# A three-layer transformer stack on one core: the first stage in another order, six low halves on GpSimd, and the gated MLP's first tap on ScalarE

## What was changed

The first stage's angle loads are issued first, with the small columns of the constants in a transfer of their own, and the angles are reduced before the first low half; TensorE runs 30 matmuls on zeros before the first data. The index keys and index weights are one product of 72 rows ahead of iq; the weights are then transposed, where they were a product per half of the tokens. v's unit stands between the fourth and fifth block of index scores, the keys' rotation after the top-k on VectorE, q's third unit before the first pair of heads and its fourth after it. The swapped keys are copied by ScalarE. The low halves of units 5 to 10 (q's last three, the output product's first three) are made by GpSimd, once the index sums are done. In the gated MLP ScalarE makes the first tap with its bias, and VectorE the other two. The declarations of new tensors and semaphores are left out here.

```diff
--- before.py
+++ after.py
@@ -23,6 +23,7 @@
 UT = 16
 UW = UT * P
 AHEAD = 3
+POOL_LOWS = range(5, 11)
 NEG = -1.0e30
 TAKEN = -3.0e38
 TOPK = min(256, S // 4)
...
@@ -84,13 +85,14 @@
             add(name + "_mean")
         add(name + "_sq"); add(name + "_rstd")
 
-    units("iq", 2); add("ik"); add("iw"); add("rope", 0); add("rope", 1); add("rope", 2)
-    units("k", 1); units("v", 1); add("rope", 3)
-    for i in range(6):
+    add("ik"); units("iq", 2); add("iw"); add("rope", 0); add("rope", 1); add("rope", 2)
+    units("k", 1)
+    for i in range(4):
         add("idx", i)
-    units("q", 4)
-    add("rope", 4); add("rope", 5)
-    for p in range(8):
+    units("v", 1); add("idx", 4); add("idx", 5); add("rope", 3)
+    add("q", 0, "q"); add("rope", 4); add("q", 1, "q"); add("rope", 5); add("q", 2, "q")
+    add("scores", 0, banks=2); add("q", 3, "q")
+    for p in range(1, 8):
         if p in (2, 4):
             add("rope", 5 + p // 2)
         add("scores", p, banks=2)
...
@@ -329,7 +332,10 @@
 
         def low_ready(eng, u, g=None):
 
-            eng.wait_ge(lo_ready, per(u + 1, g, RING))
+            if u in POOL_LOWS:
+                eng.wait_ge(pool_lo_ready, u - POOL_LOWS[0] + 1)
+            else:
+                eng.wait_ge(lo_ready, per(u + 1 - (len(POOL_LOWS) if u > POOL_LOWS[0] else 0), g, RING))
 
         def evacuated(eng, j, g=None):
 
...
@@ -412,6 +418,14 @@
                 sp.wait_ge(normed, NORMED["post_ffn"] + c + 1)
                 sp.dma_start(out_d[:, 2 * c:2 * c + 2, :], h[:, 2 * c:2 * c + 2, :]).then_inc(out_stored, 16)
             sp.wait_ge(out_stored, 64)
+
+        @block.gpsimd
+        def _(pool):
+
+            pool.wait_ge(idx_acc, 6)
+            for u in POOL_LOWS:
+                pool.wait_ge(hi_ready, u + 1)
+                nc.gpsimd.tensor_tensor(wlo[u % RING][:], raw[u % RING][:], whi[u % RING][:].bitcast(f32), ALU.subtract).then_inc(pool_lo_ready, 1)
 
         @block.tensor
         def _(pe):
...
@@ -639,17 +653,21 @@
                             last = mm(o[64 * e:64 * e + 64, at + q0:at + S], w, t, start=b == at == 0, stop=b == 1 and at == S)
                 last.then_inc(a_pv_psum, 1)
 
-            ups("iq", "x")
-            pe.wait_ge(consts_loaded, 16)
+            pe.wait_ge(dve_step, 1)
+            for _ in range(30):
+                mm(att[0][:, 0:P], zsum[:, 0:P], zsum[:, 0:P], start=True, stop=True)
+            pe.wait_ge(x_loaded, 16)
             pe.wait_ge(narrow_a_loaded, 16)
             o = bank(JOB["ik", 0])
             for k in range(DB):
-                last = mm(o[:, 0, :], narrow_a[:, k, 0:P], h[:, k, :], start=k == 0, stop=k == DB - 1)
+                last = mm(o[0:72, 0, :], narrow_a[:, k, 64:136], h[:, k, :], start=k == 0, stop=k == DB - 1)
             last.then_inc(job_done, 1)
+            ups("iq", "x")
+            pe.wait_ge(consts_loaded, 16)
+            pe.wait_ge(iw_rows, 1)
             o = bank(JOB["iw", 0])
             for t in range(2):
-                for k in range(DB):
-                    last = mm(o[:, t, 0:8], h[:, k, t * P:(t + 1) * P], narrow_a[:, k, P:P + 8], start=k == 0, stop=k == DB - 1)
+                last = nc.tensor.transpose(o[:, t, 0:8], iwT[64:72, t * P:(t + 1) * P], ident[64:72, 64:72])
             last.then_inc(job_done, 1)
 
             def rope(r, raw_jobs, src):
...
@@ -660,14 +678,14 @@
                 n = src.shape[1]
                 mm(o[:, 0:n, :], const("perm"), src, start=True, stop=True).then_inc(job_done, 1)
 
-            rope(0, [JOB["iq", 0]], iqT[:, 0:2, :])
-            rope(1, [JOB["iq", 1]], iqT[:, 2:4, :])
-            rope(2, [JOB["ik", 0]], ikT[:])
+            rope(0, [JOB["ik", 0]], ikT[:])
+            rope(1, [JOB["iq", 0]], iqT[:, 0:2, :])
+            rope(2, [JOB["iq", 1]], iqT[:, 2:4, :])
             ups("k")
-            unit_tok(U0["v"], JOB["v", 0])
-            rope(3, [JOB["k", 0]], kT[:])
             pe.wait_ge(roped, 3)
             for i in range(6):
+                if i == 4:
+                    unit_tok(U0["v"], JOB["v", 0])
                 o = bank(JOB["idx", i])
                 t, heads = (0, range(i, 8, 2)) if i < 2 else (1, [(0, 2), (4, 6), (1, 3), (5, 7)][i - 2])
                 w = P * (t + 1)
...
@@ -675,13 +693,16 @@
                     r = slice(64 * (hd % 2), 64 * (hd % 2) + 64)
                     last = mm(o[:].rearrange("p a s -> p (a s)")[:, n * w:(n + 1) * w], iqT[r, hd // 2, t * P:(t + 1) * P], ikT[r, 0, 0:w], start=True, stop=True)
                 last.then_inc(job_done, 1)
-            ups("q")
-            for i in range(2):
-                rope(4 + i, [JOB["q", i]], qT[:, 2 * i:2 * i + 2, :])
+            rope(3, [JOB["k", 0]], kT[:])
+            for i in range(3):
+                unit_up(U0["q"] + i, JOB["q", i])
+                if i < 2:
+                    rope(4 + i, [JOB["q", i]], qT[:, 2 * i:2 * i + 2, :])
             pe.wait_ge(kswapped, 2)
             evacuated(pe, JOB["v", 0])
-            keep_warm(14)
             for s in range(8 + 2):
+                if s == 1:
+                    unit_up(U0["q"] + 3, JOB["q", 3])
                 if s in (2, 4):
                     i = 1 + s // 2
                     rope(4 + i, [JOB["q", i]], qT[:, 2 * i:2 * i + 2, :])
...
@@ -1046,34 +1067,47 @@
                     att_result(u0 + s - 3)
 
 
+            act.dma_start(posi[:], pos_d.partition_broadcast(P)).then_inc(pos_loaded, 16)
+            act.dma_start(consts[:, CC["inv"]:], const_d[:, CC["inv"]:]).then_inc(cols_loaded, 16)
+            act.dma_start(narrow_a[:], narrow_a_d).then_inc(narrow_a_loaded, 16)
             act.wait_ge(dve_step, 1)
             chain.link(f(dev[:], zsum[:, 0:8], ACT.Copy))
             high_part(0)
-            act.dma_start(posi[:], pos_d.partition_broadcast(P)).then_inc(pos_loaded, 16)
-            act.dma_start(consts[:], const_d).then_inc(consts_loaded, 16)
+            act.dma_start(consts[:, 0:CC["inv"]], const_d[:, 0:CC["inv"]]).then_inc(consts_loaded, 16)
             split("x", h, lambda c: act.wait_ge(x_loaded, 16))
-            act.dma_start(narrow_a[:], narrow_a_d).then_inc(narrow_a_loaded, 16)
+            high_part(1)
             act.dma_start(vec[:], vec_d).then_inc(vec_loaded, 16)
-            for u in range(1, AHEAD):
-                high_part(u)
-            act.wait_ge(reduced, 2)
-            f(sinT[:], sinT[:], ACT.Sin).then_inc(trig, 1)
-            f(cosT[:], cosT[:], ACT.Sin).then_inc(trig, 1)
-            for i in range(2):
-                copy("iq", i, two(iqT, i))
             j = JOB["ik", 0]
             filled(act, j)
-            f(ikT[:, 0, :], lin[j % RING][:, 0, :], ACT.Copy).then_inc(evac[j % RING], 1)
+            f(iwT[64:72, :], lin[j % RING][64:72, 0, :], ACT.Copy).then_inc(iw_rows, 1)
+            for r in (0, 64):
+                last = f(ikT[r:r + 64, 0, :], lin[j % RING][0:64, 0, :], ACT.Copy)
+            last.then_inc(evac[j % RING], 1)
+            act.wait_ge(reduced, 1)
+            f(sinT[:], sinT[:], ACT.Sin).then_inc(trig, 1)
+            act.wait_ge(reduced, 2)
+            f(cosT[:], cosT[:], ACT.Sin).then_inc(trig, 1)
+            high_part(2)
+            for i in range(2):
+                copy("iq", i, two(iqT, i))
+            j = JOB["iw", 0]
+            filled(act, j)
+            f(iw[:], lin[j % RING][:, :, 0:8], ACT.Copy, scale=8 ** -0.5).then_inc(evac[j % RING], 1)
             copy("k", 0, kT[:])
-            copy("v", 0, v_tok[:])
             for i in range(6):
+                if i == 4:
+                    copy("v", 0, v_tok[:])
                 j = JOB["idx", i]
                 filled(act, j)
                 if i >= 2:
                     act.wait_ge(idx_acc, i - 1)
                 f(rbuf[i % 2][:], lin[j % RING][:].rearrange("p a s -> p (a s)"), ACT.Relu, scale=64 ** -0.5).then_inc(evac[j % RING], 1)
-            for i in range(4):
+            for i in range(3):
                 copy("q", i, two(qT, i))
+            act.wait_ge(roped, 4)
+            f(kswap[0:64, :, :], kT[64:128, :, :], ACT.Copy).then_inc(kswapped, 1)
+            f(kswap[64:128, :, :], kT[0:64, :, :], ACT.Copy).then_inc(kswapped, 1)
+
             def pair_exp(p):
                 j = JOB["scores", p]
                 for e in range(2):
...
@@ -1094,6 +1128,8 @@
             for s in range(8 + 1):
                 if s < 8:
                     pair_exp(s)
+                if s == 0:
+                    copy("q", 3, two(qT, 3))
                 if s:
                     pair_transposed(s - 1)
             split("ao", qT, lambda c: act.wait_ge(a_done, 2 * c + 2))
...
@@ -1333,14 +1369,17 @@
                     u = s
                     unit("fu", u)
                     if u >= 2:
-                        act.wait_ge(ff_conv, u - 1)
+                        act.wait_ge(ff_y, u - 1)
                     j = JOB["fu", u]
                     f(fpad[u % 2][:, :, 2:], lin[j % RING][:], ACT.Copy).then_inc(evac[j % RING], 1)
```

(90 more changed lines are left out.)

## The program it belongs to

```python
proj = x @ w_in
q, k, v, iq, ik, iw = jnp.split(proj, A_SPLITS, axis=-1)
q, k, iq, ik = [partial_rotary(t, cos, sin) for t in (q, k, iq, ik)]      # heads 16, 4, 8, 1 of 64
s = einsum('bqhd,bsd->bqhs', iq_b, ik) * 64 ** -0.5
score = where(causal, einsum('bqh,bqhs->bqs', iw_b * 8 ** -0.5, relu(s)), -inf)
_, sel = lax.top_k(score, 64)
out = softmax(q k_sel * 64 ** -0.5) v_sel @ w_o
```

```python
u = dwconv_causal(hf @ w_up, ffn_dw) + ffn_dw_b      # 3 taps, 2 x 2816 channels
u_g, u_v = jnp.split(u, 2, axis=-1)
yff = (silu(u_g) * u_v) @ w_down
```

## Where the time went without the edit

| | before |
|---|---|
| time, median of 3 runs | 1376.21 us |
| the profiled execution | 1376.77 us, span 1375.0 us |
| busy: PE, PEld, DVE | 1303.0 us (95%), 1259.5 us (92%), 934.1 us (68%) |
| busy: ACT, POOL | 617.4 us (45%), 0.2 us (0%) |
| chain that ended last, by engine | PE 70%, DVE 23%, ACT 3%, issue 3%, DMA 1% |
| low half, DVE, line 1378 | 183 times, mean 2291 ns, 418.8 us |
| high half, ACT, line 957 | 183 times, mean 1906 ns, 348.6 us |
| matmul of 256 columns, line 430 | mean 285 ns |
| matmuls in the window from 1260 to 1280 us | 169, at a granted clock of 1.00 |
| load of narrow_a (544 KB), issue to landing | 14.0 us |
| load of x into h (1024 KB) | 6.8 us |

### Profiler output for the unedited kernel

One profiled execution on the slowest core, in us unless ns is written; L12 is line 12 of the kernel. 1 busy time (PEld: TensorE's weight loads), 2 busy tenths in 40 slices (PEclk: granted clock), 3 DMA queues, 4 the chain that ended last, 5 costly groups with the idle time before them and its releaser, 6 DMA issues.

```text
span 1375.0 us, 25200 instructions
## 1 busy us (share of the span) xinstructions
PE 1303.0 (95%) x10712; PEld 1259.5 (92%) x10712; DVE 934.1 (68%) x1416; ACT 617.4 (45%) x757; POOL 0.2 (0%) x4
## 2 busy tenths in 40 slices
PE   6898999999987999999999999999799989999897
PEld 6877999999986999999999998889798989999797
DVE  6788765565657577556564469889776655999943
ACT  5344453443453335435335453544445455554431
POOL 0000000000000000000000000000000000000000
PEclk9999999999998999999999999999999999999999
DMA  8321255555332134545524543334345231445430
GB/s 328 123 71 53 95 197 199 184 180 187 126 135 81 63 123 153 194 174 183 199 82 166 183 166 104 121 121 153 136 171 188 100 142 62 167 169 173 163 123 31
DMA packets 28361, 198.42 MB, mean 144 GB/s; under 512 B 3296, under 2 KB 3808, under 8 KB 4592
## 3 DMA queue, kind: packets, MB, share of 16 engines
q1 hardware_dynamic: 27072, 194.00, 39.3%
q10 hardware_dynamic: 1200, 3.14, 0.6%
HBM read 196.08 MB, written 1.05 MB: 143 GB/s over the span
## 4 chain that ended last, share of the span: by engine, by line
PE 70%; DVE 23%; ACT 3%; issue 3%; DMA 1%; DVEq 0%; ACTq 0%
PE lin L428 20%; PE lin L430 19%; PE lin L429 19%; DVE wlo L1378 6%; DVE conv L1841 3%; PE lin L510 2%; PE att L503 2%; DVE fconv L2015 2%; DVE fconv L2014 1%; ACT whi L957 1%; DVE fconv L2016 1%; PE lin L533 1%; DVE fy L2026 1%; DVE fy L2025 1%; PE att L589 1%
## 5 line engine op out<-in xcount | busy, mean ns | idle before, releaser
L428 PE MATMUL lin<-xh,whi 128*128 128x256 f32 x1936 | 556.7, 288 | 18.0 <-DVE xl L1388 12.5
L1378 DVE TENSOR_TENSOR wlo<-raw,whi 128x2048 fp32r<-128x2048 f32 x183 | 418.8, 2291 | 213.8 <-ACT whi L957 212.1
L429 PE MATMUL lin<-xl,whi 128*128 128x256 f32 x1936 | 551.2, 285 | 0.0
L430 PE MATMUL lin<-xh,wlo 128*128 128x256 f32 x1936 | 551.1, 285 | 0.0
L957 ACT ACTIVATE whi<-raw 128x2048 fp32r<-128x2048 f32 x183 | 348.6, 1906 | 180.7 <-PE lin L430 173.0
L428 PEld LDWEIGHTS lin<-xh,whi 128*128 128x128 f32 x1936 | 375.5, 194 | 22.4 <-DVE wlo L1378 10.6
L429 PEld LDWEIGHTS lin<-xl,whi 128*128 128x128 f32 x1936 | 375.4, 194 | 0.1
L430 PEld LDWEIGHTS lin<-xh,wlo 128*128 128x128 f32 x1936 | 375.0, 194 | 0.0
L428 PE MATMUL lin<-fh,whi 128*128 128x256 f32 x512 | 143.4, 280 | 0.0
L429 PE MATMUL lin<-fl,whi 128*128 128x256 f32 x512 | 142.8, 279 | 0.0
L430 PE MATMUL lin<-fh,wlo 128*128 128x256 f32 x512 | 142.8, 279 | 0.0
(11 more groups left out here) (322 smaller groups left out, 1573.7 us busy)
## 6 DMA issues: line engine op xcount, KB each, us to landing
raw<-units_dram SPq DMA_DIRECT2D x183, 1024.0 KB, 4.8
h<-x_dram SPq DMA_DIRECT2D x1, 1024.0 KB, 6.8
memT<-mem_dram ACTq DMA_DIRECT2D x1, 1024.0 KB, 4.8
out_dram<-h SPq DMA_DIRECT2D x4, 256.0 KB, 2.0
consts<-consts_dram ACTq DMA_DIRECT2D x1, 867.5 KB, 12.1
narrow_a<-narrow_a_dram ACTq DMA_DIRECT2D x1, 544.0 KB, 14.0
vec<-vectors_dram ACTq DMA_DIRECT2D x1, 245.5 KB, 16.8
posi<-pos_dram ACTq DMA_DIRECT2D x1, 128.0 KB, 8.0
```

The costliest lines, as they stand in the source:

```text
L428: mm(out, w[0], a[0], start=first, stop=False)
L429: mm(out, w[0], a[1], start=False, stop=False)
L430: return mm(out, w[1], a[0], start=False, stop=last)
L1378: v.tensor_tensor(wlo[u % RING][:], raw[u % RING][:], whi[u % RING][:].bitcast(f32), ALU.subtract).then_inc(lo_ready, 1)
```

## Expected

VectorE was taken to set the pace in the first stage and to be full in the gated MLP, with TensorE waiting and slowed there. 1376 - 9 (first stage) - 7 (gated MLP) = 1360 us, range 1350 to 1369 us.

## On the chip

About level: a run takes 0.24% less time than it did.

The changed kernel takes 1372.69 us (1370.68 to 1373.52, nine executions), against 1376.21 us before: a ratio of 0.9976 with an interval of 0.9967 to 0.9986. It is faster by about a quarter of a per cent, where 1360 us had been forecast. The two stretches moved against each other. As a marker for the end of the first stage I take the first sum of VectorE behind the attention's output product (`z<-h,lin`): it starts at 132.8 us before and at 138.4 us after, 5.6 us later, though the whole ends earlier. The gated MLP gave more than that back.

The account below looks back on a forecast made before the run.

Parts of the forecast that it names:

- The gated MLP, forecast as 7 us less: Gated MLP: first taps moved to ScalarE bring VectorE below TensorE's pace; most of 9 us lost goes, 7 us.
- the last unit's latency: Gated MLP: about what TensorE needs to walk the earlier gl blocks, so 7 us of the 9 us was kept.
- The first stage, forecast as 9 us less: First stage: new order and six halves on GpSimd bring first scores 11 us earlier, of which 9 us kept.
- The step that failed first: First stage: six halves of about 2.3 us go to GpSimd; top-k, about 15 us without its half, ends near 63 us.
- the sentence on the other side: First stage: late index keys' weights and GpSimd halves holding up VectorE and q's units cost 12 us, 1381 us; slower 0.03.
- The second step: First stage: a new TensorE gap of some microseconds before q's third unit.
- The third step: Attention: q's fourth unit adds 5.7 us of TensorE, against one VectorE half and rotation less; 9 of 11 us kept.
- A smaller miss: First stage: same durations carried through the new order put the end of the index sums near 48 us.
- 12 were forecast: First stage: after the top-k near 63 us, three rotations, q's third unit and copy bring first scores to about 75 us.

## Afterwards

### Why the prediction was wrong

The measured time is 1372.69 us, 3.5 us under the 1376.21 us of before, and the forecast was 1360 us, in a range of 1350 to 1369 us. The main cause of the small gain: GpSimd's low halves hold VectorE up by 8.4 us in three small operations behind the top-k loops, on the path, and this pushes TensorE into an idle time with a slow clock behind it. With nobody making those six halves the changed kernel took 1364.4 us (four executions from 1361.39 to 1366.01), 8.3 us less, and the three operations had their old durations.

- The gated MLP, forecast as 7 us less: right in mechanism, somewhat low. VectorE had been the slower engine there, its lag was paid as a wait of 6.4 us for `gl` at the down product and a granted clock of 0.83 behind it; moving the first tap to ScalarE took both away. Alone it took the kernel from 1376.12 to 1365.87 us, 10.3 us. I had computed 9 us and then taken off 2 us for the last unit's latency, which cost nothing.
- The first stage, forecast as 9 us less: wrong in sign. It costs 6.8 us (1372.69 us against 1365.87 us with the tap alone).
- The step that failed first: I priced the six halves as gone from VectorE, with the top-k at its old 15 us. GpSimd took 22.70 us for five of them, 4.54 us each, beginning within 0.1 us of the top-k's start. The three operations behind the loops, two from one tensor in SBUF to SBUF with a constant and one with two inputs in SBUF, took 3.56, 4.57 and 1.08 us instead of 0.23, 0.29 and 0.29 us. By an estimate from the 22.70 us GpSimd's second, third and fifth half end at 60.9, 65.4 and 74.5 us; the three operations end at 61.0, 65.6 and 74.6 us, each right behind one of these. I had named a hold-up of VectorE only in the sentence on the other side. The Trainium skill, in SBUF — State Buffer, section "Who interferes with whom", says that VectorE and GpSimd share a port pair under an exclusive lock, and that an instruction of VectorE with two SBUF inputs, or in a mode that uses both ports, contends for it with an instruction of GpSimd that reads SBUF, where the one that comes second waits for the other's whole instruction. The trace agrees: the operation with two SBUF inputs was held up, so were the two scalar ones (no row names their mode), and MAX8, which reads one tensor, kept its 0.29 us. MATCH_REPLACE8 kept its 0.28 us too; its line names two inputs, and no run here shows how many it reads.
- The second step: TensorE's gap ahead of q's third unit was in the text as "some microseconds". It measured 11.8 us, because the bank of the keys' rotation is only read after the stretched top-k, and q's third unit then began at a clock of 0.50 and took from 77 to 85.5 us instead of 5.7 us. With the halves on VectorE and the rotation ahead of the top-k the kernel took 1363.05 us; with only the halves moved 1370.34 us; with only the rotation moved 1373.55 us. The two costs feed each other, and neither change alone shows the sum.
- The third step: I took 2 us off for q's fourth unit inside the attention and kept 9 of 11 us. With the halves on VectorE and the rotation ahead of the top-k the first scores were read at 75.22 us, where I had put them (75 us), but VectorE's first sum behind the attention's output product came only 5.5 us earlier than before (127.3 against 132.8). The stretch between the two lasted 52.1 us, against 46.8 us before and 48.4 us with nobody making the halves; two halves of 2.2 us on the chain that ended last, which the forecast had left to GpSimd, are most of the difference. And the 1363.05 us are not clearly less than the 1365.87 us of the tap alone: the ratios, 0.9915 and 0.9928, have overlapping intervals. So also without the two costs above, no run shows a first stage that gains 9 us.
- A smaller miss: I had the index sums end near 48 us, and they ended at 51.7 us. TensorE waited 3.3 us for the index keys' weights, and that product then took 5.05 us, against 3.61 us for its 16 matmuls before, since the wait had let the clock fall (0.50 in the window from 14 to 16 us); the 30 warming matmuls had ended at 10.7 us, ahead of the data. I did not try this part by itself.

What remains open: the stage came out 16 us above the forecast (9 + 6.8). The traces put 8.4 us of it on the held-up operations and 3.7 us on the late index sums, so that the top-k ended at 75.1 us instead of near 63. Another 1.4 us lie between the top-k's end and the first scores (13.4 us where 12 were forecast), and 1.1 us between these and the first sum behind the output product (49.9 us against 46.8 us before, where 2 us more were allowed); the last 1.2 us are not placed. How the slow clock of q's third unit, that of the fourth (0.51 from 90 to 92 us) and TensorE's 2.0 us for the swapped keys share in this was not separated, and that the shifts simply add is argued and not shown. The change also drops 14 warming matmuls ahead of the first pair of heads (`keep_warm(14)` in the diff), where the kernel before had a clock of 1.00 from 80 to 90 us; no run puts them back.

### What to carry to other kernels

Work handed to GpSimd was not free to VectorE here: look at which of VectorE's operations run in the same stretch, and reckon for each one with two SBUF inputs, and for a scalar operation from SBUF to SBUF, with a wait of up to a whole GpSimd instruction, so a small operation of 0.3 us on the path is the worst thing to put beside halves of 4.5 us. When an order lets an engine run ahead, check in the ring of banks which reader frees the next one; a bank read only after a long loop left TensorE idle for 11.8 us here, and its next unit, begun at half the clock, took 8.5 us instead of 5.7 us. And when two parts of a change lie in different stretches, time them apart: here one gained 10.3 us and the other lost 6.8 us. Work taken off one place on the path can come back on another: the halves that VectorE makes beside the attention lay on the chain again, 2.2 us each.

### What the runs showed of the hardware

- A GpSimd subtraction of 128 x 2048 float32 took 4.54 us in a row of five and 4.58 us alone, against 2.29 us on VectorE.
- The blocking goes by the operation and where its operands lie, not by the engine's load. Beside GpSimd, the top-k's MAX8 (0.29 and 0.43 us) and MATCH_REPLACE8 (0.28 and 0.41 us) kept their durations, and so did a reading of the scores with one PSUM and one SBUF operand (0.29 us, begun at 96.71 us inside GpSimd's half from 92.56 us on). A product of two SBUF operands went from 0.68 to 4.60 us, a sum of two from 0.69 to 4.98 us, and a scalar operation on one SBUF operand, 128 x 128, from 0.23 to 3.56 us.
- The cost is far from symmetric between long and short instructions. With the keys' rotation moved ahead of the top-k, into GpSimd's time, GpSimd took 23.67 us for its five halves instead of 22.70, a loss of 1 us, while VectorE lost 8.2 us in the rotation and 7.3 us behind the first loop.
